# Rounded two-part products for two means, and joined mask and suffix-triangle products, in a stack of mixers and feed-forwards

### Which function is being tuned?

```python
def gla_mixer(...):                       # linear attention, 4 heads, value width 256, chunks of 64 tokens
    ...
    o = (o_intra + o_inter).reshape(bsz, seqlen, H, DV)
    o = rms_norm(o, norm_w) * jax.nn.silu(g.reshape(bsz, seqlen, H, DV))

def stick_breaking(h, w_in, q_gain, k_gain, w_o):    # 16 heads of 64
    q, k, v = jnp.split(h @ w_in, 3, axis=-1)
    q = rms_norm_2(heads(q), q_gain)
    k = rms_norm_2(heads(k), k_gain)
    ...
        z = jnp.einsum('bhtd,bhsd->bhts', q[:, :, t0:kend], k[:, :, :kend]) * scale
        mask = s_pos[None, :] < t_pos[:, None]
        log_stay = jnp.where(mask, jax.nn.log_sigmoid(-z), 0.0)
        later = lax.cumsum(log_stay, axis=3, reverse=True) - log_stay
        weight = jnp.where(mask, jnp.exp(jax.nn.log_sigmoid(z) + later), 0.0)
```

### What does the change do?

Linear attention: VectorE adds the two squared halves of a head and splits the sum into a rounded high part and a remainder; the mean is two products of rounded ones with these. Stick-breaking: ScalarE squares q a second time into a rounded tile, VectorE subtracts it from the plain square, and the q mean is two products with a rounded copy of `blk64`; the k mean stays one f32 product. The mask of key blocks 1 and 3 is added by one product whose output is two separated 128-column pieces and whose moving operand is the mask repeated by a zero stride (`both` and `twice`, which the MLA layer uses already). The triangles of the suffix sums run over the whole 1280 columns in three pieces, ahead of the products with ones. MLA's k mean and k reciprocal root count on the semaphores of q's instead of their own (those lines are left out here).

```diff
         e_tok = take(TB)
         g_cd = take(16, w=2)
         assert used[0] <= scratch_len
+        g_sqh, g_sql, g_ones = a_hi[:, 8, :], a_lo[:, 8, :], a_hi[:, 9, 0:P]
         g_x = g_state.rearrange("p c n -> p (c n)")
         s_gk, s_gab, s_gln, s_gcum = sem("gla_gate"), sem("gla_gate_abs"), sem("gla_gate_log"), sem("gla_gate_sums")
         s_gge, s_geg, s_gqk = sem("gla_to_end_log"), sem("gla_decays"), sem("gla_qk_decayed")
         s_gv, s_ggp, s_ggx, s_ggs = (sem("gla_v_copied"), sem("gla_g_product"), sem("gla_g_scaled"), sem("gla_g_silu"))
         s_gket, s_gke, s_gsc, s_gp = sem("gla_k_turned"), sem("gla_k_tokens"), sem("gla_scores"), sem("gla_scores_masked")
         s_gkv, s_gst, s_go, s_goc = sem("gla_chunk_kv"), sem("gla_states"), sem("gla_o"), sem("gla_o_copied")
-        s_gsq, s_gm, s_gr = sem("gla_squares"), sem("gla_mean"), sem("gla_rstd")
+        s_gsq, s_gss, s_gm, s_gr = (sem("gla_squares"), sem("gla_squares_split"), sem("gla_mean"), sem("gla_rstd"))
 
 
         SBO = [0, 512, 1024, 896]
...
         k_z = [ps[:, 3 * e:3 * e + 3, :].rearrange("p b n -> p (b n)") for e in range(2)]
         k_hi, k_lo = [a[:, 8:11, :].rearrange("p k n -> p (k n)") for a in (a_hi, a_lo)]
         k_ident, k_mask = k_hi[:, SBN:SBN + P], k_hi[:, SBN + P:SBN + 2 * P]
+        k_sqh, k_sql = a_hi[:, 7, :], a_lo[:, 7, :]
+        k_blk = w_hi[:, (first_chunk["sb"] + 1) % 2, CHUNK - P:CHUNK]
         k_ones, k_later = k_lo[:, SBN:SBN + P], k_lo[:, SBN + P:SBN + 2 * P]
         s_kpq, s_ksq, s_kraw, s_kmean = sem("sb_q_product"), sem("sb_squares"), sem("sb_qk_copied"), sem("sb_means")
+        s_ksl = sem("sb_squares_low")
         s_kln, s_kr, s_kqn = sem("sb_q_mean_read"), sem("sb_rstd"), sem("sb_qk_normed")
         s_kvc, s_kvt, s_kv = sem("sb_v_copied"), sem("sb_v_turned"), sem("sb_v_tokens")
         s_kz, s_kl, s_ksp, s_klt, s_kw = (sem("sb_z"), sem("sb_log"), sem("sb_softplus_split"), sem("sb_log_weight"),
...
                     mm.then_inc(s_go, 1)
 
                 def mean(hd):
-                    pe.wait_ge(s_gsq, hd + 1)
-                    for v in range(2):
-                        mm = pe.matmul(ps[:, 6, :], ones, g_sq[:, v, :], start=(v == 0), stop=(v == 1))
-                    mm.then_inc(s_gm, 1)
+                    pe.wait_ge(s_gss, hd + 1)
+                    pe.matmul(ps[:, 6, :], g_ones, g_sqh, start=True, stop=False)
+                    pe.matmul(ps[:, 6, :], g_ones, g_sql, start=False, stop=True).then_inc(s_gm, 1)
 
                 pe.wait_ge(s_res, 8)
                 for tb in range(TB):
...
                     features(pe, ps[:, 7, :], c0 % 2, 256, P, P).then_inc(s_used, 1)
 
                 def means(w):
-                    for k in range(2):
-                        pe.wait_ge(s_ksq, 2 * w + k + 1)
-                        pe.matmul(ps[:, 6 + k, :], const("blk64"), k_sq[:, k, :], start=True, stop=True).then_inc(s_kmean, 1)
+                    pe.wait_ge(s_ksl, w + 1)
+                    pe.matmul(ps[:, 6, :], k_blk, k_sqh, start=True, stop=False)
+                    pe.matmul(ps[:, 6, :], k_blk, k_sql, start=False, stop=True).then_inc(s_kmean, 1)
+                    pe.wait_ge(s_ksq, 2 * w + 2)
+                    pe.matmul(ps[:, 7, :], const("blk64"), k_sq[:, 1, :], start=True, stop=True).then_inc(s_kmean, 1)
 
                 def proj_v(w, part, bank=6):
                     if part == 0:
...
                             pe.matmul(k_z[e][:, SBO[kb]:SBO[kb] + SBW[kb]], k_k[r, kb * P:(kb + 1) * P],
                                       k_q[r, kb * P:T], start=(kb != 3), stop=False, skip_group_check=True)
                     for e in range(2):
-                        for kb in kb_order:
+                        pe.matmul(both(k_z[e], SBO[1], SBO[3]), k_ident, twice(k_mask), start=False, stop=True,
+                                  skip_group_check=True)
+                        for kb in (0, 2):
                             mm = pe.matmul(k_z[e][:, SBO[kb]:SBO[kb] + P], k_ident, k_mask, start=False, stop=True,
                                            skip_group_check=True)
                         mm.then_inc(s_kz, 1)
...
                 def later_sums(u, e):
 
                     pe.wait_ge(s_ksp, 2 * u + e + 1)
-                    for kb in range(TB):
-                        for k2 in range(kb, TB):
+                    for at, n in ((0, T), (T, T), (2 * T, 2 * P)):
+                        for a in (k_hi, k_lo):
+                            pe.matmul(k_z[e][:, at:at + n], k_later, a[:, at:at + n], start=False, stop=True,
+                                      skip_group_check=True)
+                    for kb in range(TB - 1):
+                        for k2 in range(kb + 1, TB):
                             for a in (k_hi, k_lo):
-                                mm = pe.matmul(k_z[e][:, SBO[kb] + (k2 - kb) * P:SBO[kb] + SBW[kb]],
-                                               k_later if k2 == kb else k_ones, a[:, SBO[k2]:SBO[k2] + SBW[k2]],
-                                               start=False, stop=True, skip_group_check=True)
+                                mm = pe.matmul(k_z[e][:, SBO[kb] + (k2 - kb) * P:SBO[kb] + SBW[kb]], k_ones,
+                                               a[:, SBO[k2]:SBO[k2] + SBW[k2]], start=False, stop=True,
+                                               skip_group_check=True)
                     mm.then_inc(s_klt, 1)
 
                 def weighted(u, ahead):
...
                 def squares(w):
                     for k in range(2):
                         act.wait_ge(s_kraw, 2 * w + k + 1)
+                        if k == 0:
+                            act.activation(k_sqh, k_q, ACT.Square)
                         act.activation(k_sq[:, k, :], (k_q, k_k)[k], ACT.Square).then_inc(s_ksq, 1)
 
                 def rstds(w):
...
                     states(hd, g_last if last else [((6, 0), (7, 0))] * 4)
                     dve.wait_ge(s_go, hd + 1)
                     dve.tensor_copy(g_o, ps[:, 6:8, :]).then_inc(s_goc, 1)
+                    dve.wait_ge(s_gsq, hd + 1)
+                    dve.tensor_tensor(g_sq[:, 0, :], g_sq[:, 0, :], g_sq[:, 1, :], ALU.add)
+                    split(g_sqh, g_sql, g_sq[:, 0, :]).then_inc(s_gss, 1)
                     if not last:
                         qk_decayed(hd + 1)
                     head_out(hd, last)
...
                         dve.wait_ge(s_kz, 2 * w)
                     dve.tensor_tensor((k_q, k_k)[k], ps[:, 6 + k, :], norm_rstd, ALU.mult).then_inc(s_kraw, 1)
 
+                def square_low(w):
+                    dve.wait_ge(s_ksq, 2 * w + 1)
+                    dve.tensor_tensor(k_sql, k_sq[:, 0, :], k_sqh.bitcast(F32), ALU.subtract).then_inc(s_ksl, 1)
+
                 def v_scaled(w, bank=6):
                     wait_used(c0 + 2 * w + 1)
                     dve.tensor_tensor(k_vt, ps[:, bank, :], norm_rstd, ALU.mult).then_inc(s_kvc, 1)
...
                         raw(u + 1, 0)
                     softplus(u, 1)
                     if ahead:
+                        square_low(u + 1)
                         raw(u + 1, 1)
                     softplus_split(u, 1)
                     if ahead:
...
                 dve.wait_ge(s_rstd, norm_of["sb"] + 1)
                 raw(0, 0, True)
                 raw(0, 1, True)
+                dve.tensor_copy(k_blk, const("blk64"))
+                square_low(0)
                 qk_normed(0)
                 v_scaled(0, 3)
                 pair(0, False, True)

```

More of the change, by code:

```diff
@@ L597, in build_program @@
         s_mkxs, s_msl = sem("mla_k_rope_square"), sem("mla_q_squares_low")
[L598 to L602, removed]
+        s_mh = sem("mla_latents_normed")
+        s_mpq, s_mpk, s_msq, s_mm = (sem("mla_q_product"), sem("mla_k_product"), sem("mla_heads_squared"),
+                                     sem("mla_qk_means"))
+        s_mln, s_mr, s_mq, s_mv = (sem("mla_q_means_read"), sem("mla_qk_rstd"), sem("mla_heads_ready"),
+                                   sem("mla_v_copied"))
         s_ms, s_mx, s_mnb, s_mqm = (sem("mla_scores"), sem("mla_max"), sem("mla_max_turned"), sem("mla_max_in_q"))
@@ L1148, in k_mean @@
                     pe.wait_ge(s_msq, 3 * w + 3)
-                    pe.matmul(ps[:, 6, :], const("blk64"), m_sq[:, 2, :], start=True, stop=True).then_inc(s_mmk, 1)
+                    pe.matmul(ps[:, 6, :], const("blk64"), m_sq[:, 2, :], start=True, stop=True).then_inc(s_mm, 1)
                 def scores(u, par, e, first):
@@ L1684, in q_rstd @@
                     for e in range(2):
-                        act.wait_ge(s_mm, 2 * w + e + 1)
+                        act.wait_ge(s_mm, 3 * w + e + 1)
                         act.activation(m_r[:, e, :], ps[:, 6 + e, :], ACT.Ln, bias=EPS).then_inc(s_mln, 1)
@@ L1694, in k_rstd @@
                 def k_rstd(w):
-                    act.wait_ge(s_mmk, w + 1)
-                    rstd(m_r[:, 2, :], ps[:, 6, :], 1.0 / 64).then_inc(s_mrk, 1)
```

(7 more changed lines are left out.)

### What did one profiled run look like?

The page is one execution under the profiler, slowest core; times in us unless marked ns, Lnnn a source line. Parts: engine busy times, 40 slices in busy tenths (PEclk is TensorE's granted clock), DMA queues, the critical chain, the costliest instruction groups (busy, mean ns, idle before and its releaser), DMA issues.

```text
span 2921.4 us, 36341 instructions
## 1 busy us (share of the span) xinstructions
PE 2881.2 (99%) x13592; PEld 2334.8 (80%) x13592; DVE 1289.0 (44%) x1484; ACT 562.9 (19%) x814; POOL 1848.6 (63%) x1822
## 2 busy tenths in 40 slices
PE   9999999999989999999999999999999999999998
PEld 6778887888867778888888888788888777788887
DVE  5765444414356654414434223443244445443241
ACT  4541221000124441000101101210001444300000
POOL 5546548777752238777775566677777444577775
PEclk9999999999999999999999999999999999999999
DMA  4112112232220102222232222222322111222322
GB/s 153 58 67 90 65 54 101 87 107 101 81 87 28 38 29 87 92 103 101 84 128 77 73 101 72 75 99 88 106 92 98 51 65 50 71 87 88 106 92 88
DMA packets 38583, 242.35 MB, mean 83 GB/s; under 512 B 4288, under 2 KB 4672, under 8 KB 16608
## 3 DMA queue, kind: packets, MB, share of 16 engines
q1 hardware_dynamic: 37296, 237.19, 23.3%
q10 hardware_dynamic: 1200, 3.96, 0.4%
HBM read 239.04 MB, written 2.10 MB: 83 GB/s over the span
## 4 chain that ended last, share of the span: by engine, by line
PE 92%; DVE 3%; ACT 1%; POOL 1%; DVEq 1%; issue 0%; ACTq 0%; DMA 0%; POOLq 0%; SPq 0%
PE ps L400 66%; PE ps L433 12%; PE ps L1370 1%; PE ps L1339 1%; PE ps L1156 1%; PE ps L1297 1%; POOL w_lo L698 1%; PE ps L1175 1%; PE ps L1356 1%; PE ps L1383 1%; PE ps L1287 1%; POOL w_hi L710 1%; PE ps L1329 0%; DVEq L2240 0%; DVEq L1839 0%
## 5 line engine op out<-in xcount | busy, mean ns | idle before, releaser
L710 POOL CAST w_hi<-raw 128x512 fp32r<-128x512 f32 (+1 forms) x909 | 676.1, 760 | 1055.4 <-PE ps L400 842.6
L698 POOL TENSOR_TENSOR w_lo<-raw,w_hi 128x512 fp32r<-128x512 f32 (+1 forms) x909 | 1220.2, 1354 | 0.1
L400 PE MATMUL ps<-h_hi,w_hi 128*128 128x512 f32 x1904 | 753.1, 396 | 3.2 <-DVE h_lo L1850 3.0
L400 PE MATMUL ps<-h_hi,w_lo 128*128 128x512 f32 x1904 | 741.9, 390 | 0.0
L400 PE MATMUL ps<-h_lo,w_hi 128*128 128x512 f32 x1904 | 741.6, 389 | 0.0
L400 PEld LDWEIGHTS ps<-h_hi,w_hi 128*128 128x128 f32 x1904 | 357.8, 188 | 81.2 <-issue 5.6
L400 PEld LDWEIGHTS ps<-h_lo,w_hi 128*128 128x128 f32 x1904 | 358.0, 188 | 75.8 <-issue 3.8
L400 PEld LDWEIGHTS ps<-h_hi,w_lo 128*128 128x128 f32 x1904 | 357.7, 188 | 75.5
L400 PE MATMUL ps<-a_hi,w_hi 128*128 128x512 f32 x816 | 319.6, 392 | 2.2 <-issue 1.4
L400 PE MATMUL ps<-a_lo,w_hi 128*128 128x512 f32 x816 | 318.2, 390 | 0.0
L400 PE MATMUL ps<-a_hi,w_lo 128*128 128x512 f32 x816 | 318.2, 390 | 0.0
(11 more groups left out here) (303 smaller groups left out, 3620.3 us busy)
## 6 DMA issues: line engine op xcount, KB each, us to landing
raw<-weights SPq DMA_DIRECT2D x169, 1024.0 KB, 4.8
raw<-weights SPq DMA_DIRECT2D x64, 704.0 KB, 4.0
raw<-weights SPq DMA_DIRECT2D x8, 640.0 KB, 3.9
raw<-weights SPq DMA_DIRECT2D x8, 512.0 KB, 3.6
x<-x_in SPq DMA_DIRECT2D x8, 256.0 KB, 6.3
x_out<-x SPq DMA_DIRECT2D x1, 2048.0 KB, 6.3
scr<-phase_ret ACTq DMA_DIRECT2D x1, 1536.0 KB, 7.8
scr<-phase_mla ACTq DMA_DIRECT2D x1, 640.0 KB, 6.4
```

The lines of the kernel that those rows point to most:

```text
L400: mm = pe.matmul(out_ap, a, b, start=(i == 0 and not begun), stop=(i == n - 1 and ended))
L698: pool.tensor_tensor(w_lo[:, slot, parts[j]], raw[:, slot, parts[j]], w_hi[:, slot, parts[j]].bitcast(F32), ALU.subtract).then_inc(s_split ...
L710: pool.tensor_copy(w_hi[:, slot, piece], raw[:, slot, piece]).then_inc(s_hi[j], 1)
```

### How long did it take before?

| | before |
|---|---|
| median of 3 runs | 2925.62 us (2921.76 to 2926.03) |
| profiled execution | 2923.27 us, span 2921.4 us |
| TensorE matmuls busy | 2881.2 us (99%) |
| GpSimd busy | 1848.6 us (63%) |
| VectorE busy | 1289.0 us (44%) |
| ScalarE busy | 562.9 us (19%) |
| TensorE's share of the chain that ended last | 92% |
| linear attention, first L1017 to last L1053 | 253.7 to 417.3 us from the start |
| stick-breaking, first L1329 to last L1370 | 2275.0 to 2511.6 us from the start |

### What was predicted before the run?

TensorE was taken to bound both changed stretches. Linear attention -3.4 us and stick-breaking -0.2 (q mean -3.2, masks +4.4, triangles -2.4, late splits +1) gave about -3.6 us: forecast 2922 us, range 2916 to 2927.

### What happened to the run time?

New time over old: 0.9968, so close to no change.

The changed kernel takes 2913.32 us in the median (2911.16 to 2916.41, 7 runs) against 2925.62 us (2921.76 to 2926.04, 7 runs). The ratio is 0.9968 with a 95% interval of 0.9959 to 0.9977: faster by 0.32%, about 9.4 us of 2925.62, with 6.7 to 12.0 us in the interval.

What follows compares the result with a forecast made beforehand.

Steps and rivals of the forecast that it cites:

- The likeliest case: Whole kernel: change within 0.2% (5.9 us), chance 0.65; total about -3.6 us, forecast 2922 us.
- strongest other side: Stick-breaking: joined masks at full rate (0.12 us for 256 columns), +4.4 becomes about -1.9, 2916 us; chance of faster 0.28.
- the price of a joined mask: Stick-breaking masks: 0.52 us each as in MLA, two replacing four, +0.55 us per pair, +4.4 in all.
- Linear attention: Rounded mean on TensorE: 1.26 us less per head, three heads keep 3.8, last loses 0.4, sum -3.4 us.
- the last head's loss: Linear attention, last head: only 2.81 us of residual as cover, mean starts about 1.7 us later, loses 0.4.
- The q mean and the triangles: Stick-breaking: q mean 0.86 to 0.46 us, -3.2 over eight pairs; triangles about -0.15 per head, -2.4 over sixteen.
- Late splits: Stick-breaking: 1 us added for splits that now arrive late.
- a wait for the first suffix product: Stick-breaking loop: VectorE's subtraction was said to fall where that engine already waits for this product.

### Why was the prediction right on most terms and wrong on the largest?

**What made the kernel faster.** TensorE is the bound, and the change shortens its chain by 7.9 us, by the starts of equal products in the two traces: 3.1 us in linear attention and 4.8 us in stick-breaking. With linear attention's mean alone the ratio was 0.9984 (0.9975 to 0.9994), with the three stick-breaking edits alone 0.998 (0.997 to 0.999), and with both 0.9968 (0.9959 to 0.9977).

**The likeliest case was missed.** The prediction put 0.65 on a change within 0.2% and forecast 2922 us, a gain of 3.6. The measured gain is 0.32%. The median of 2913.3 us lies under the range of 2916 to 2927; the ratio, applied to the time before, gives 2916.3. The outcome is the case that the prediction named as its strongest other side: joined masks at full rate, 2916 us. That 2916.3 meets this figure so closely is in part luck: that case adds up to -9.9 us, the traces to -7.9, since linear attention, the q mean and the triangles, and the masks too, each saved a little less than that case has.

**The step that failed: the price of a joined mask.** The prediction read 0.52 us from MLA, where a joined mask starts at 889.18 and the next product at 889.70, and so charged +4.4 us. That gap belongs to the product ahead of it. In the records of the kernel before, the last f32 pass of the scores starts at 889.148 and the joined mask at 889.176, 28 ns later, while successive f32 passes of 512 columns start 0.43 us apart: the mask's record opens while the pass ahead still holds the array. About 0.40 of the 0.52 us is that pass. The timeline of the kernel before has the two passes in one row, ahead of the joined mask, the two single ones and the next product:

```profile
888.72 1.02 PE L1156 MATMUL ps<-scr 128*128 128x512 f32 x2
889.18 0.68 PE L1158 MATMUL ps<-h_hi 128*128 128x256 f32 x1
889.70 0.33 PE L1161 MATMUL ps<-h_hi 128*128 128x128 f32 x2
889.87 0.45 PE L400 MATMUL ps<-a_hi,w_hi 128*128 128x512 f32 x1
```

The first row ends at 889.74 and each pass is recorded as 0.59 us long, so the second begins at 889.15 and its turn lasts to about 889.58, well past 889.18. The same shows behind the last f32 mean of linear attention: its last pass starts at 417.34 us, the rounded product behind it at 417.37, and the one after that only at 418.00, 0.63 us where such a product otherwise takes 0.23. With the joined mask issued three times in MLA, each further one cost 0.12 us. With it issued behind the two single masks it held 0.17 us, the single ones took the long gap (0.57 us instead of 0.17), and MLA kept its length. In stick-breaking the masks fell from 0.95 to 0.74 us a pair, both in the changed kernel and with the joined masks alone: -1.7 us over eight pairs where +4.4 was charged, an error of 6.1 us in a sum of -3.6.

The Trainium skill, "Perfetto Trace Analysis", section "Tensor Engine Instruction (MATMUL, LD_WEIGHTS)", has a matmul's reported start at the beginning of its operand prefetch and calls the reported end an estimate. By that a start may lie well ahead of the product's own turn, and the 28 ns between the two starts agree.

**Linear attention: right, but for the size of the last head's loss.** The prediction took 1.26 us off each of three heads and added 0.4 to the last, -3.4 us. Measured: 1.28 us from mean to mean, and -3.1 in all. VectorE's sum and split arrive 1.1 us before the gate product of head 1 ends (336.25 against 337.40 us), so there they are free. In the last head only 2.8 us of residual stands ahead of the mean; the mean starts 1.75 us later against the output product, as forecast (1.7), and the head loses more than it saves. That loss is 0.7 us rather than 0.4; 0.6 of it falls at the mean, whose two products take 0.57 us there behind an idle array, not 0.46.

**The q mean and the triangles: right, with gains a little smaller than forecast.** The two means of a pair went from 1.76 to 1.45 us, -0.31 where -0.4 was said. Each suffix stretch went from 2.70 to 2.58 us, -0.12 where -0.15 was said. Per pair: -0.21 - 0.24 - 0.31 = -0.76, from 30.06 to 29.30 us.

**Late splits: 1 us, but in another place.** The prediction added 1 us for splits that arrive late; that the amount came out is luck. In the loop TensorE has no new wait. The subtraction does fall into an idle stretch of VectorE, though not, as the prediction had it, a wait for the first suffix product: it is the wait for k's projection, 1.49 us long in the kernel before and 0.81 in the changed one, and the q mean starts only at 2328.13 us:

```profile
2324.26 0.68 DVE L2381 TENSOR_TENSOR a_lo<-scr,a_hi 128x512 fp32r<-128x512 f32 x1
2325.75 0.69 DVE L2377 TENSOR_TENSOR scr<-ps,scr 128x512 f32<-128x512 f32 x1 [0.81 <-PE ps L400]
```

The 1.0 us is paid once, before the first pair. There the q mean waits for ScalarE's second square (0.63 us) and VectorE's subtraction (0.81 us). It starts 1.37 us later against the first v product, the two means take 0.38 us less, and the first scores come 11.38 instead of 10.40 us after the first v product:

```profile
2274.01 0.63 ACT L1782 ACTIVATE a_hi<-scr 128x512 fp32r<-128x512 f32 x1
2274.55 1.13 ACT L1783 ACTIVATE scr<-scr 128x512 f32<-128x512 f32 x2
2275.20 0.81 DVE L2381 TENSOR_TENSOR a_lo<-scr,a_hi 128x512 fp32r<-128x512 f32 x1 [0.21 <-ACT scr L1783]
2276.06 0.50 PE L1331 MATMUL ps<-a_hi,w_hi 128*128 128x512 f32 x1 [1.93 <-DVE a_lo L2381]
```

These are rows of the changed kernel's timeline; the last says that TensorE's wait of 1.93 us ended with the subtraction, and the one before it that the subtraction waited for the plain square, the first of ScalarE's two in the second row. The rounding of `blk64` on VectorE ended at 2274.99 us and held nothing up.

**What stays open.** The traces explain 7.9 us, the ratio says 9.4, and 7.9 lies inside its interval of 6.7 to 12.0. Part of the rest may be the granted clock: after stick-breaking it stood at the lower level (1.2 of 2.4 GHz) for 3.4 us in all three profiles with the old loop, costing about 1.6 us, and in none of the five with an edited loop. Why was not isolated. Another such stretch near 194 us, ahead of everything that was changed, lasted 3.4 or 6.8 us with no relation to the edits. Executions of one kernel spread by 4 to 5 us, and the spread goes with the mean granted clock: the changed kernel took 2911.2 and 2911.3 us at 0.996, 2912.6 and 2913.3 at 0.995, and 2916.2 to 2916.4 at 0.994.

### What carries over to other kernels?

Before a gap between two matmul starts is booked to the first of them, look at the product ahead of it: in this kernel the first record behind an f32 product of 512 columns mostly looks about 0.4 us too long. It doesn't always: in the kernel before, seven of the eight products that follow stick-breaking's k mean start 0.42 us after its last pass and hold 0.34 us; why these differ is open. Price a form from a place where it stands behind its own kind, or by the whole stretch from one fixed product to another. And when a f32 mean is replaced by a split and two rounded products, look at the first and the last iteration, where nothing covers the split: here they cost 1.0 and 0.7 us while the steady state paid nothing.

### What did the runs show of the hardware that was not expected?

A rounded product whose moving operand repeats 128 columns by a zero stride and whose output is two separated 128-column pieces costs no more than one 128-column product: 0.12 us each when repeated, against 0.11 to 0.12 for a single 128-column one with its own weight load, and 0.12 for a 256-column one with a contiguous operand (2326.57 to 2326.69 us in the changed kernel). So joining two saves nearly the whole second product (0.21 us for the two joins of a pair). A product's visible cost also depends on what comes ahead: the same joined mask shows 0.52 us behind f32 scores of 128 rows, 0.22 behind the f32 scores of stick-breaking, and 0.17 behind a rounded product.
